# Order of TensorE's work within a step of stick-breaking attention, and pace of the projections woven into it

### What is the reference?

```python
def stick_breaking_attention(q, k, v):
    """A[t,s] = sigmoid(z_ts) * prod_{s<j<t} (1 - sigmoid(z_tj)), s < t"""
    ...
        z = jnp.einsum('bqhd,bkhd->bhqk', qb, k).astype(jnp.float32) * scale
        strict = kpos[None, :] < tq[:, None]
        log_1m = jnp.where(strict, jax.nn.log_sigmoid(-z), 0.0)
        after = lax.cumsum(log_1m, axis=3, reverse=True) - log_1m
        w = jnp.where(strict, jnp.exp(jax.nn.log_sigmoid(z) + after), 0.0)
        o = jnp.einsum('bhqk,bkhd->bqhd', w.astype(dt), v)
```

### What does the change do?

On TensorE the step's order becomes `first` of head i, `fourth` of head i-3, the `yield` (a projection part or a spare), and only then `second` of head i-1. The fill is drawn once per `yield` instead of twice, and steps 0 and 1 have two yields. ScalarE's and VectorE's loops get the same number of yields; their order inside a step stays.

```diff
-        def twice(gen):
-            while True:
-                next(gen, None)
-                next(gen, None)
-                yield
 ...
                     for i in range(11):          # TensorE
                         if i < 8:
                             first(i)
+                        if i >= 3:
+                            fourth(i - 3)
+                        yield
+                        if i < 2:
+                            yield
                         if 1 <= i < 9:
                             second(i - 1)
-                        if i >= 3:
-                            fourth(i - 3)
-                        yield
 ...
-                weave(stick(), twice(filled(f, 2)))
+                weave(stick(), filled(f, 2))
 ...
                         if 2 <= i < 10:          # ScalarE, and likewise VectorE
                             third(i - 2)
                         yield
+                        if i < 2:
+                            yield
 ...
-                weave(stick(), twice(f))
+                weave(stick(), f)
 ...
-                weave(stick(), with_side(twice(f)))
+                weave(stick(), with_side(f))
```

More of the change, by code:

```diff
@@ L927, in stick @@
                             first(i)
-                        if 1 <= i < 9:
-                            second(i - 1)
                         if i >= 3:
@@ L932, in stick @@
                         yield
+                        if i < 2:
+                            yield
+                        if 1 <= i < 9:
+                            second(i - 1)
                 def fill():
```

### What does the profiler show before the change?

One profiled execution on the slowest core, in us unless ns is written; L12 is line 12 of the kernel. 1 busy time (PEld: TensorE's weight loads), 2 busy tenths in 40 slices (PEclk: granted clock), 3 DMA queues, 4 the chain that ended last, 5 costly groups with the idle time before them and its releaser, 6 DMA issues.

```text
span 1519.2 us, 25231 instructions
## 1 busy us (share of the span) xinstructions
PE 1388.5 (91%) x10642; PEld 1318.5 (87%) x10642; DVE 965.8 (64%) x1638; ACT 658.6 (43%) x1062; POOL 23.1 (2%) x48
## 2 busy tenths in 40 slices
PE   2899799999988898999998989999999998999996
PEld 1788699999977778999988879899998887899996
DVE  5667967886567466766466476566556556576654
ACT  1334345444354445444444354544444344444442
POOL 0000000000000000000000000000000000000000
PEclk9878699999999999999999899999999889999998
DMA  9836436777635443554544223344553322345451
GB/s 385 281 118 253 170 111 233 267 253 252 213 143 222 166 140 122 198 179 143 192 154 153 93 102 112 130 178 174 172 197 137 121 87 84 112 168 193 151 183 55
DMA packets 41197, 258.26 MB, mean 170 GB/s; under 512 B 4587, under 2 KB 6795, under 8 KB 16508
## 3 DMA queue, kind: packets, MB, share of 16 engines
q1 hardware_dynamic: 34320, 211.53, 39.4%
q0 software_dynamic: 5856, 42.21, 7.5%
q10 hardware_dynamic: 908, 2.91, 0.5%
HBM read 255.29 MB, written 1.08 MB: 169 GB/s over the span
## 4 chain that ended last, share of the span: by engine, by line
PE 75%; DVE 13%; ACT 7%; issue 3%; DMA 2%; DVEq 0%; ACTq 0%
PE bank L563 21%; PE bank L565 21%; PE bank L564 21%; PE bank L568 10%; DVE t L1488 7%; ACT t L1060 3%; DVE t L1518 2%; DVE t L1491 2%; DMA t<-wall 1%; ACT t L1069 1%; PE bank L785 1%; DVE t L1750 1%; DMA t<-crow 1%; ACT t L1193 1%; PE bank L755 1%
## 5 line engine op out<-in xcount | busy, mean ns | idle before, releaser
L563 PE MATMUL bank<-t 128*128 128x256 f32 (+1 forms) x3056 | 879.1, 288 | 27.6 <-DVE t L1488 14.3
L565 PE MATMUL bank<-t 128*128 128x256 f32 (+1 forms) x3056 | 867.1, 284 | 0.0
L564 PE MATMUL bank<-t 128*128 128x256 f32 (+1 forms) x3056 | 866.3, 283 | 0.0
L1488 DVE TENSOR_TENSOR t<-t 128x256 f32<-128x256 f32 (+7 forms) x583 | 579.5, 1007 | 232.5 <-ACT t L1060 182.8
L563 PEld LDWEIGHTS bank<-t 128*128 128x128 f32 x3056 | 582.3, 191 | 39.0 <-issue 22.3
L564 PEld LDWEIGHTS bank<-t 128*128 128x128 f32 x3056 | 583.2, 191 | 1.3
L565 PEld LDWEIGHTS bank<-t 128*128 128x128 f32 x3056 | 582.1, 190 | 0.3
L1060 ACT ACTIVATE t<-t 128x2048 fp32r<-128x2048 f32 (+3 forms) x213 | 364.5, 1713 | 50.8 <-PE bank L565 46.5
L568 PE MATMUL bank<-t 128*128 128x256 f32 (+9 forms) x1256 | 247.1, 367 | 76.1 <-DMA t<-consts 24.6
L568 PEld LDWEIGHTS bank<-t 128*128 128x128 f32 (+4 forms) x1256 | 181.5, 209 | 114.5 <-issue 34.2
L1488 DVE TENSOR_TENSOR t<-bank,t 128x256 f32<-128x256 f32 (+6 forms) x234 | 101.2, 441 | 150.6 <-PE bank L565 93.9
(11 more groups left out here) (81 smaller groups left out, 270.0 us busy)
## 6 DMA issues: line engine op xcount, KB each, us to landing
t<-wall SPq DMA_DIRECT2D x150, 1024.0 KB, 4.8
t<-wall SPq DMA_DIRECT2D x64, 704.0 KB, 4.1
t<-wall POOLq DMA_DIRECT2D x40, 1024.0 KB, 5.7
t<-wall SPq DMA_DIRECT2D x6, 512.0 KB, 3.8
t<-scratch SPq DMA_DIRECT2D x1, 2048.0 KB, 10.3
t<-wall SPq DMA_DIRECT2D x2, 576.0 KB, 3.7
t<-xin ACTq DMA_DIRECT2D x1, 1024.0 KB, 9.5
out<-t SPq DMA_DIRECT2D x1, 1024.0 KB, 3.9
```

The source lines that it names most:

```text
L563: e.matmul(out, lh, rh, start=first, stop=False, skip_group_check=True)
L564: e.matmul(out, lh, rl, start=False, stop=False, skip_group_check=True)
L565: return e.matmul(out, ll, rh, start=False, stop=last, skip_group_check=True)
L1488: return e.tensor_tensor(out, a, b, op)
```

### How fast was the old version?

| | |
|---|---|
| median of 3 runs | 1523.12 us (1518.61 to 1527.82) |
| the profiled execution | 1520.94 us, span 1519.2 us |
| TensorE matmul busy | 1388.5 us, 91% |
| VectorE busy | 965.8 us, 64% |
| ScalarE busy | 658.6 us, 43% |
| mean granted TensorE clock | 0.956 of full |
| chain that ended last | TensorE 75%, VectorE 13%, ScalarE 7%, issue 3%, DMA 2% |

### Faster or slower?

New time over old: 0.9884, so faster.

| | before | after |
|---|---|---|
| median, same chip | 1521.88 us (4 runs) | 1506.78 us (4 runs) |
| ratio, 95% interval | | 0.9884 (0.9857 to 0.9910) |
| the profiled execution | 1520.94 us | 1505.76 us |
| its span | 1519.2 us | 1504.0 us |
| TensorE busy | 1388.5 us | 1381.9 us |

What follows compares the result with a forecast made beforehand. The prediction took TensorE's in-order program, not full in the mixer's stretch of about 70 us, as the bound. About 7.5 us of waits plus 3.5 us of fillers made 11 us, so 1512 us, range 1504 to 1521.

Steps and rivals of the forecast that it cites:

- The main cause: In the stick-breaking mixer: sums placed last in the step hide VectorE's 1.04 us; 6 to 9 of 11.5 us waits go.
- The second term: At the mixer's end: 9 fillers fall away at 0.43 us each, 3.8 us less, about 3.5 in the sum.
- The step that failed here: Behind the mixer: the work is mostly TensorE's and shifts with it; no size of its own.
- projection parts now reach seven steps instead of five: In the mixer's steps: only the last two pairs have a mere filler before them; part of the 6 to 9 us.
- two or three waits of 1 to 2 us: On TensorE in the mixer: what remains where a 2.29 us weight split and 1.22 us modulation product delay VectorE.
- The rival: In the mixer: 13 modulation products instead of 11 wait for weights, holding heads up 17 us; about 1529 us, slower 0.05.

### Why was the prediction right?

The forecast was 1512 us with a range of 1504 to 1521, and faster; measured were 1506.8 us against 1521.9 us. The gain is 15.1 us where 11 were forecast. "The stretch" is the part of the program that changed, 71.1 us long before and 57.2 us after.

**The main cause, as forecast: TensorE no longer waits for VectorE between the scores of one head and the sums of the head before.** Before, it asked for the sums right behind the scores, and stood still for 1.2 us or more a step while VectorE took the scores and made the operand: 11.5 us of waits in seven, the longest 3.1 us. With TensorE's order changed and everything else as before, these waits are gone, and the kernel took 1505.7 us against 1523.6 us, a ratio of 0.9888 (0.9869 to 0.9907); the whole change has 0.9884 (0.9857 to 0.9910). With the new order left out and the rest of the change kept, the kernel took 1520.6 us against 1523.6 us. Of the two things that the order moves, the greater is that the sums go behind the projection parts: alone it shortened the stretch by 11.6 us (ratio 0.9882, 0.9861 to 0.9903), and bringing only the values forward shortened it by 5.0 us (0.9924, 0.9902 to 0.9947). Both together shortened it by 15.1 us.

**The size of that term was a little too small.** Forecast were 6 to 9 us out of the 11.5 us of waits, 7.5 us in the sum. In the changed kernel 9.1 us of them are gone and TensorE's whole idle time in the stretch fell by 8.7 us (12.7 to 4.0). Where the order alone was changed it fell by 10.8 us (12.7 to 1.9), and the same matmuls took 4.3 us less. The sum had no term for that: it priced all matmuls at full clock, though the waits also cost clock. Before, the granted clock was 0.95 in this stretch, a loss of 3.4 us of full-speed time; with the order alone it was 1.00. The changed kernel did not get this back: its clock there is 0.94, and it lost 3.4 us as well, for the reason given below.

**The second term, 3.5 us for nine fillers fewer, came true in the stretch and not in the time.** The price of a filler was right: with nine put back into the changed kernel the stretch grew from 57.2 to 60.3 us, 3.1 us. But the kernel's time moved by no more than its uncertainty (ratio 0.9906, 0.9887 to 0.9925), and taking nine out of the kernel with the new order shortened the stretch from 56.0 to 53.1 us without a shorter time (1508.2 us against 1505.7 us). The step that failed here is that the work behind shifts with the end of the stretch. TensorE's idle time behind it is indeed the same in all these kernels (59.9 to 60.2 us), but its clock is not. Without the nine fillers the program lost 34.7 us of full-speed time behind the stretch where it lost 28.1 us with them, and in the changed kernel 29.8 us where it lost 27.9 us.

So it is in part luck how near the forecast came. In the profiled executions the stretch gave 13.9 of the 15.2 us between the spans; but the clock behind the stretch alone changed the time by up to 6 us from kernel to kernel, and the forecast had nothing for it.

**That projection parts now reach seven steps instead of five was counted as a help and is none.** With the spreading and fewer fillers but the old order the stretch was as long as before, 71.4 us. With the new order and 13 fillers in both, the stretch is 60.3 us with the spreading and 56.0 us without it. Two parts in front of the sums take TensorE about 5.6 us and one part about 2.8 us, as an estimate from 24 matmuls of 0.12 us each; so long VectorE and ScalarE have to make the operand. Forecast were two or three waits of 1 to 2 us where VectorE is late for its own reasons. One came, of 2.03 us, and others under 0.8 us: a ScalarE copy of 1.90 us, a weight split of 2.29 us and a modulation product of 1.23 us stood ahead of the next scores.

That wait then cost clock. The changed kernel between 500 and 516 us (length, then busy us and records of PE, PEld, DVE, ACT and POOL, then granted clock, DMA share and GB/s):

```profile
500.00:504.00 4.00, 2.68 (x23) 2.48 (x21) 3.80 (x4) 0.16 (x1) 0.00 (x0) 1.00 0.19 57
504.00:508.00 4.00, 2.52 (x10) 2.06 (x10) 2.18 (x5) 2.53 (x6) 0.53 (x1) 0.74 0.76 272
508.00:512.00 4.00, 4.00 (x16) 3.13 (x16) 1.49 (x3) 3.10 (x5) 0.00 (x0) 0.50 0.59 246
512.00:516.00 4.00, 4.00 (x26) 3.61 (x26) 3.28 (x2) 1.07 (x2) 0.00 (x0) 0.91 0.01 2
```

TensorE stood still for 2.03 us up to 504.71 and did six passes in 1.11 us. Then, just before 506 us, the clock fell to half (1.2 GHz instead of 2.4), and it came back about 7 us later; the next eight passes took 3.08 us. From the four rows it lost 4 x (0.26 + 0.50 + 0.09) = 3.4 us of full-speed time there. With the nine fillers put back, the clock falls at the same place and loses as much. The Trainium skill, page "TensorE: Matmul & The Clock Gate", section "HAM oscillation — how this bites in real kernels", tells of a kernel that waits for transfers and starts its next piece of work at the halved clock. The trace agrees in part: a wait for another engine stands in the place of the transfer, and the first six passes behind it still ran at full clock.

**The rival, that two more modulation products would stall on their weights, did not come true:** VectorE waited 1.6 us for them in the stretch, where 17 us had been reckoned for the case against.

What stays open is why the clock far behind the stretch differs with the number of fillers and with the order, where the same work runs with the same waits. The stretch lengths, and the clock of single slices, are from one profiled execution of each kernel; only the ratios and the mean clocks of whole executions rest on several.

### What carries over to other kernels?

On an engine that runs in order, put work that needs nothing between producing an operand for another engine and asking for that engine's answer. Here the new order alone, with no work taken away, gave as much as the whole change, and moving three matmuls a step behind the projection parts gave 11.6 of the 15.1 us by which that order shortens the stretch. Look at how long the other engines can be late (here copy, split and product, 5.4 us) rather than at their shortest reply (1.04 us): with two parts in front no wait for the operand was left, with one part a wait of 2.03 us came. Price a wait of TensorE by its idle time and by the half clock that may follow it. Judge a few microseconds saved in a stretch by the time of the whole kernel, and look at the clock behind the stretch before looking for new waits there.

### What did the runs show of the hardware?

The price of a wait depends on what it does to the clock. In the kernel with the old order and spread parts, TensorE's waits of 4.27, 3.02 and 2.04 us in the stretch were each followed by the half clock, and the granted clock of the stretch is 0.90. In the kernel with only the order changed, the longest wait in the stretch is 1.19 us and the clock stays at 1.00.

The same pattern of work and waits does not always have the same effect. About 52 us behind the stretch all kernels have the same pause of TensorE. These are the slices of the changed kernel there, and then those of the changed kernel with the nine fillers put back:

```profile
588.26:590.26 2.00, 0.07 (x1) 0.00 (x0) 2.00 (x1) 0.25 (x1) 0.00 (x0) 1.00 0.00 0
590.26:592.26 2.00, 1.67 (x10) 1.70 (x11) 2.00 (x6) 1.39 (x2) 0.00 (x0) 0.75 0.34 74
592.26:594.26 2.00, 2.00 (x11) 2.00 (x10) 1.86 (x4) 1.23 (x2) 0.00 (x0) 0.50 0.96 397
```

```profile
591.96:593.96 2.00, 0.07 (x1) 0.00 (x0) 2.00 (x1) 0.26 (x1) 0.00 (x0) 1.00 0.00 0
593.96:595.96 2.00, 1.67 (x14) 1.70 (x15) 2.00 (x6) 1.39 (x2) 0.00 (x0) 1.00 0.35 82
595.96:597.96 2.00, 2.00 (x18) 2.00 (x18) 1.86 (x4) 1.23 (x2) 0.00 (x0) 1.00 0.92 377
```

Busy times agree to 0.01 us on every engine, and yet the clock fell to half in the first kernel and stayed full in the second. So the waits near a place do not tell alone whether the clock falls there.
